# The gated expert rows of a token summed on TensorE alone, with a diagonal of gates for each of the eight picks

## The diff under test

All eight picks of a chunk are gated on TensorE with diagonals, and the shared expert's rows go into the same accumulation as a matmul with the identity: nine matmuls for each of eight channel tiles. VectorE reads the group from PSUM, scales it by the condition's factor and adds it to `X` in one operation; ScalarE's scaling, GpSimd's addition, VectorE's four gated sums and the separate turn of `sums` are gone. GpSimd makes 32 diagonals instead of 16. The first group stands ahead of the decode group, and the group of the next chunk ahead of the mean of a chunk. The gates `gk` lie elsewhere, since the diagonals take their place. In the routing `PK` is 4 instead of 5, so one one-hot of each 128 tokens moves from GpSimd to VectorE. Semaphores that nobody waits for any more are left out of the diff.

```diff
@@ -303,7 +303,7 @@
         top = view(OB, 2320, TT * 8, "p (t k) -> p t k", t=TT)
         idxf = view(OB, 2360, TT * 8, "p (t k) -> p t k", t=TT)
         posk = view(OB, 2400, TT * 8, "p (t k) -> p t k", t=TT)
-        gk = view(OB, 2440, TT * 8, "p (t k) -> p t k", t=TT)
+        gk = view(work, 16288, TT * 8, "p (t k) -> p t k", t=TT)
         tilek = view(OB, 2480, TT * 8, "p (t k) -> p t k", t=TT)
         slotk = view(OB, 2520, TT * 8, "p (t k) -> p t k", t=TT)
...
@@ -363,7 +362,7 @@
         gated = view(work, 12416, 2 * D, "p (b c t) -> p b c t", b=2, c=KC)
         pdec = view(work, 14464, D)
         lnr2 = view(work, 15488, 4 * LW, "p (b r t) -> p b r t", b=2, r=2)
-        NPE = 4
+        NPE = TOPK
         diag = view(OB, 0, 4 * NPE * P, "p (t k n) -> p t k n", t=4, k=NPE)
         gkd, dsel = view(tiny, 0, 1), view(tiny, 8, DEC)
         mg = [view(work, at, KC * HALF, "p (c t) -> p c t", c=KC) for at in (13840, 6000)]
@@ -405,7 +404,7 @@
             eng.wait_ge(s_hd[0], 48)
             eng.wait_ge(s_hd[1], 32)
 
-        PK = 5
+        PK = 4
 
         def visits(i, big, small, k):
 
@@ -807,7 +806,6 @@
             sp.dma_start(pdec[0:DEC * TOPK, :], yrows[SEQ * TOPK:NT * TOPK, :]).then_inc(s_f1[4], 16)
             for t in range(4):
                 if t == 3:
-                    sp.wait_ge(s_cmb, TOPK - NPE)
                     sp.wait_ge(s_pa, 1)
                 sp.dma_start(picks[t % 3].rearrange("p k d -> p (k d)"),
                              yrows[t * P * TOPK:(t + 1) * P * TOPK, :].rearrange("(p k) d -> p (k d)", k=TOPK)).then_inc(s_f1[t], 16)
@@ -1175,34 +1173,34 @@
                                        shWD[:, f, hf * 512:(hf + 1) * 512], start=(f == 0), stop=(f == 1))
                     mm.then_inc(t_y, 1)
 
+            def gated_turn(t):
+                pe.wait_ge(s_f1[t], 16)
+                pe.wait_ge(s_dg, t + 2)
+                if t < 2:
+                    pe.wait_ge(t_yc, 2 * TT)
+                else:
+                    pe.wait_ge(s_f3, t)
+                for m in range(KC):
+                    o = ps[:, 2 * (t % 2) + m // 4, m % 4 * P:(m % 4 + 1) * P]
+                    pe.matmul(o, sums[t][:, m * P:(m + 1) * P], ident, start=True, stop=False)
+                    for k in range(NPE):
+                        mm = pe.matmul(o, picks[t % 3][:, k, m * P:(m + 1) * P], diag[:, t, k, :], start=False, stop=(k == NPE - 1))
+                mm.then_inc(s_pa, 1)
+
+            gated_turn(0)
             pe.wait_ge(s_f1[4], 16)
-            pe.wait_ge(s_dg, 1)
-            pe.wait_ge(t_yc, 2)
             for m in range(KC):
                 part, o = slice(m * P, (m + 1) * P), ps[:, 6, m * DEC:(m + 1) * DEC]
                 pe.matmul(o, pdec[0:DEC * TOPK, part], dsel[0:DEC * TOPK, :], start=True, stop=False)
                 mm = pe.matmul(o, sums[4][0:DEC, part], ident[0:DEC, 0:DEC], start=False, stop=True)
             mm.then_inc(s_f2, 1)
-            for t in range(4):
-                pe.wait_ge(s_f1[t], 16)
-                pe.wait_ge(s_dg, t + 2)
-                if t < 2:
-                    pe.wait_ge(t_yc, 2 * TT)
-                else:
-                    pe.wait_ge(s_ea, t - 1)
-                for m in range(KC):
-                    for k in range(NPE):
-                        mm = pe.matmul(ps[:, 2 * (t % 2) + m // 4, m % 4 * P:(m % 4 + 1) * P], picks[t % 3][:, k, m * P:(m + 1) * P],
-                                       diag[:, t, k, :], start=(k == 0), stop=(k == NPE - 1))
-                mm.then_inc(s_pa, 1)
+            for t in range(3):
+                gated_turn(t + 1)
                 if t:
                     variance_pe(pe, t - 1)
-                pe.wait_ge(s_cmb, (TOPK - NPE) * (t + 1))
-                pe.wait_ge(s_f3, t + 1)
-                for m in range(KC):
-                    mm = pe.transpose(ps[:, 4 + m // 4, m % 4 * P:(m % 4 + 1) * P], sums[t][:, m * P:(m + 1) * P], ident)
-                mm.then_inc(s_f2, 1)
                 mean_pe(pe, t)
+            variance_pe(pe, 2)
+            mean_pe(pe, 3)
             variance_pe(pe, 3)
 
 
@@ -1384,17 +1382,14 @@
                     act.wait_ge(t_y, 2 * j + hf + 1)
                     act.activation(sums[t][0:rows, hf * 512:(hf + 1) * 512], ps[0:rows, 2 * (j % 2) + hf, :], ACT.Copy)\
                        .then_inc(t_yc, 1)
-            for t in range(4):
-                act.wait_ge(s_pa, t + 1)
-                since(act, s_xa, t - 1)
-                for m in range(KC):
-                    ins = act.activation(gated[:, t % 2, m, :], ps[:, 2 * (t % 2) + m // 4, m % 4 * P:(m % 4 + 1) * P], ACT.Copy,
-                                         scale=md[:, G2 + m, 0:1])
-                ins.then_inc(s_ea, 1)
+            for t in range(3):
                 if t:
                     deviation_act(act, t - 1)
                     affine_act(act, t - 1)
                 square_act(act, t)
+            deviation_act(act, 2)
+            square_act(act, 3)
+            affine_act(act, 2)
             deviation_act(act, 3)
             affine_act(act, 3)
 
@@ -1484,11 +1479,6 @@
                 for k in range(NPE):
                     ins = pool.tensor_scalar(diag[:, t, k, :], ident, gk[:, t, k:k + 1], None, ALU.mult)
                 ins.then_inc(s_dg, 1)
-            pool.wait_ge(s_laf, KC)
-            for t in range(4):
-                x = X[:, :, t * P:(t + 1) * P]
-                pool.wait_ge(s_ea, t + 1)
-                pool.tensor_tensor(x, x, gated[:, t % 2, :, :], ALU.add).then_inc(s_xa, 1)
             for p in range(4):
                 gate(pool, "pool", s_ga[p], nq * 16 + (32 if p == 0 else 16))
 
@@ -2058,31 +2048,28 @@
                         gate(dve, "dve", s_y, visits(i, 2, 1, k) + (7 + hf))
                         dve.tensor_copy(yb[:, k % 2, hf * 512:(hf + 1) * 512], ps[:, 3 if k % 2 else 4 + hf, :]).then_inc(s_yc, 1)
 
+            def resid_sums(t):
+                dve.wait_ge(s_pa, t + 1)
+                for m in range(KC):
+                    x = X[:, m, t * P:(t + 1) * P]
+                    ins = dve.scalar_tensor_tensor(out=x, in0=ps[:, 2 * (t % 2) + m // 4, m % 4 * P:(m % 4 + 1) * P], scalar=md[:, G2 + m, 0:1],
+                                                   in1=x, op0=ALU.mult, op1=ALU.add)
+                ins.then_inc(s_f3, 1)
+
             dve.wait_ge(s_laf, KC)
+            resid_sums(0)
             dve.wait_ge(s_f2, 1)
             dec = view(tiny, 64, KC * DEC, "p (c b) -> p c b", c=KC)
             dve.tensor_tensor(dec, ps[:, 6, 0:KC * DEC].rearrange("p (c b) -> p c b", c=KC), md[:, G2:G2 + KC, 1:NCOND], ALU.mult).then_inc(s_fy, 1)
             dve.wait_ge(s_fy, 1)
             dve.tensor_tensor(X[:, :, SEQ:NT], X[:, :, SEQ:NT], dec, ALU.add).then_inc(s_f3, 1)
-            for t in range(4):
-                dve.wait_ge(s_f1[t], 16)
-                dve.wait_ge(t_yc, 2 * t + 4)
-                for k in range(NPE, TOPK):
-                    n = (TOPK - NPE) * t + k - NPE
-                    if k > NPE:
-                        dve.wait_ge(s_cmb, n)
-                    dve.scalar_tensor_tensor(out=sums[t], in0=picks[t % 3][:, k, :], scalar=gk[:, t, k:k + 1],
-                                             in1=sums[t], op0=ALU.mult, op1=ALU.add).then_inc(s_cmb, 1)
+            for t in range(3):
                 if t:
                     normalize_dve(dve, t - 1)
-                dve.wait_ge(s_f2, t + 2)
-                dve.wait_ge(s_xa, t + 1)
-                for m in range(KC):
-                    x = X[:, m, t * P:(t + 1) * P]
-                    ins = dve.scalar_tensor_tensor(out=x, in0=ps[:, 4 + m // 4, m % 4 * P:(m % 4 + 1) * P], scalar=md[:, G2 + m, 0:1],
-                                                   in1=x, op0=ALU.mult, op1=ALU.add)
-                ins.then_inc(s_f3, 1)
                 centre_dve(dve, t)
+                resid_sums(t + 1)
+            normalize_dve(dve, 2)
+            centre_dve(dve, 3)
             normalize_dve(dve, 3)
             dve.wait_ge(s_ln, 12)
             g, b = S("ln2_g"), S("ln2_b")
```

More of the change, by code:

```diff
@@ L278, in decoder_step @@
         s_gd, s_dg = sem("decode_gates"), sem("gate_diagonals")
-        s_pa, s_ea, s_xa = sem("gated_turned"), sem("gated_scaled"), sem("gated_added")
+        s_pa = sem("gated_turned")
         s_f2, s_f3, s_f4 = sem("ff_transposed"), sem("ff_resid"), sem("y_stored")
@@ L354, in decoder_step @@
         ida = view(work, 16280, 4).bitcast(I32)
-        gkk = view(work, 16288, TT * TOPK, "p (t k) -> p t k", t=TT)
         assert 16288 + TT * TOPK <= 16480
```

## The program it belongs to

```python
    w = jnp.take_along_axis(scores, idx, axis=1)
    w = w / jnp.sum(w, axis=-1, keepdims=True) * ROUTED_SCALE
    gates = jnp.einsum('nk,nke->ne', w, jax.nn.one_hot(idx, N_EXPERTS, dtype=jnp.float32)).astype(h.dtype)
    ...
    routed, _ = lax.scan(expert, jnp.zeros_like(t), (w_exp_gate, w_exp_up, w_exp_down, gates.T))
    shared = (jax.nn.silu(t @ w_sh_gate) * (t @ w_sh_up)) @ w_sh_down
    return (routed + shared).reshape(B, L, D)
    ...
        ffn = _moe(h, w_router[l], router_bias[l], w_exp_gate[l], w_exp_up[l], w_exp_down[l],
                   w_sh_gate[l], w_sh_up[l], w_sh_down[l])
        x = _layernorm(DN_ALPHA * x + g2 * ffn, ln2_g[l], ln2_b[l])
```

## Baseline

| | |
|---|---|
| time, median of 3 (lowest to highest) | 1845.16 us (1844.14 to 1849.97) |
| profiled execution: its own time, its span | 1849.65 us, 1847.8 us |
| mean granted TensorE clock (share of 2.4 GHz) | 0.962 |
| busy share of the span: TensorE, VectorE, ScalarE, GpSimd | 92%, 31%, 25%, 16% |
| chain that ended last, by engine | TensorE 71%, DMA 11%, VectorE 9%, ScalarE 5%, issue 2%, GpSimd 2% |

### Its profile

The page is one execution under the profiler, slowest core; times in us unless marked ns, Lnnn a source line. Parts: engine busy times, 40 slices in busy tenths (PEclk is TensorE's granted clock), DMA queues, the critical chain, the costliest instruction groups (busy, mean ns, idle before and its releaser), DMA issues.

```text
span 1847.8 us, 26405 instructions
## 1 busy us (share of the span) xinstructions
PE 1705.9 (92%) x8996; PEld 1132.6 (61%) x8996; DVE 579.9 (31%) x1489; ACT 458.7 (25%) x1040; POOL 302.6 (16%) x493
## 2 busy tenths in 40 slices
PE   5999789999999899799999599999999999999975
PEld 2854468577858788588887445455444544444575
DVE  1213750586048734200136711111111111111144
ACT  1314651464145433200002111111111111111223
POOL 0000110022001100000000722222222222222311
PEclk8999989999999999899999699999999999999987
DMA  9113441211120099454011489999999999998441
GB/s 397 78 46 131 176 162 46 92 48 43 55 92 3 9 401 342 167 231 167 22 69 47 158 337 411 416 404 400 397 408 403 401 397 394 369 386 351 196 195 35
DMA packets 57197, 410.31 MB, mean 222 GB/s; under 512 B 12955, under 2 KB 18716, under 8 KB 29986
## 3 DMA queue, kind: packets, MB, share of 16 engines
q1 hardware_dynamic: 36210, 365.65, 49.9%
q0 software_dynamic: 19184, 42.58, 6.0%
q10 hardware_dynamic: 1728, 1.05, 0.2%
HBM read 391.79 MB, written 42.07 MB: 235 GB/s over the span
## 4 chain that ended last, share of the span: by engine, by line
PE 71%; DMA 11%; DVE 9%; ACT 5%; issue 2%; POOL 2%; SPq 0%; POOLq 0%; ACTq 0%; DVEq 0%
PE ps L957 12%; PE ps L1116 11%; PE ps L916 9%; DMA arena<-wexp 8%; PE ps L894 6%; PE ps L1121 5%; PE ps L1140 5%; PE ps L1147 3%; PE ps L997 3%; DMA arena<-wq 2%; PE ps L865 2%; PE ps L1195 2%; DVE arena L1606 2%; ACT arena L625 2%; PE ps L1102 2%
## 5 line engine op out<-in xcount | busy, mean ns | idle before, releaser
L1116 PE MATMUL ps<-arena 128*128 128x512 f32 x592 | 266.0, 603 | 10.5 <-DMA arena<-wexp 9.1
L1116 PEld LDWEIGHTS ps<-arena 128*128 128x128 f32 x592 | 111.2, 193 | 151.9 <-issue 151.9
L916 PE MATMUL ps<-Hb,arena 128*128 128x260 f32 x768 | 173.5, 390 | 0.0
L916 PEld LDWEIGHTS ps<-Hb,arena 128*128 128x128 f32 x768 | 148.8, 194 | 24.1 <-ACT arena L1251 0.5
L2050 DVE TENSOR_TENSOR arena<-ps,arena 128x256 f32<-128x256 f32 x73 | 26.2, 359 | 418.4 <-ACT arena L1365 418.4
L1469 POOL DMA_INDIRECT yrows<-arena x72 | 74.6, 1036 | 429.7 <-issue 429.7
L957 PE MATMUL ps<-Hb,arena 128*128 128x260 f32 x512 | 124.0, 397 | 14.6 <-DMA arena<-wq 14.1
L1121 PE MATMUL ps<-arena 128*64 128x256 f32 x1152 | 132.3, 382 | 1.5 <-issue 0.9
L1140 PE MATMUL ps<-arena 128*128 128x512 f32 x288 | 129.6, 592 | 0.0
L2059 DVE COPY arena<-ps 128x512 f32<-128x512 f32 x108 | 74.7, 692 | 152.1 <-PE ps L1140 105.8
L957 PEld LDWEIGHTS ps<-Hb,arena 128*128 128x128 f32 x512 | 100.8, 198 | 32.5 <-DMA arena<-wq 14.8
(11 more groups left out here) (339 smaller groups left out, 2262.9 us busy)
## 6 DMA issues: line engine op xcount, KB each, us to landing
arena<-wexp SPq DMA_DIRECT2D x73, 2048.0 KB, 16.2
arena<-wq SPq DMA_DIRECT2D x44, 2048.0 KB, 8.5
arena<-wexp SPq DMA_DIRECT2D x72, 1024.0 KB, 19.4
arena<-yrows SPq DMA_DIRECT2D x4, 4096.0 KB, 18.8
arena<-st_in SPq DMA_DIRECT2D x8, 1024.0 KB, 10.1
Xb<-vs POOLq DMA_DIRECT2D x16, 512.0 KB, 9.8
st_out<-arena SPq DMA_DIRECT2D x8, 1024.0 KB, 9.4
Xb<-xT SPq DMA_DIRECT2D x2, 2080.0 KB, 17.6
```

The source lines that it names most:

```text
L916: mm = pe.matmul(ps[:, bank, 0:HALF], ring[:, q % 4, a, c, :], H[:, c, halves[b][0]:halves[b][1]], start=(c == 0), stop=(c == KC - 1))
L1116: mm = pe.matmul(ps[:, 0, :], xe[:, 0, c, :], GU[k % 4][:, c, :], start=(c == 0), stop=(c == KC - 1))
```

## A guess before measuring

It took the hops between engines to bound the stage behind the expert loop, the bound then moving to TensorE. A tail loss of about 5.5 us less about 2 us won in routing gave +3.5: 1848.7 us, range 1843 to 1855.

## On the chip

New time over old: 1.0039, so close to no change.

The changed kernel took 1853.65 us (median of six runs, 1851.34 to 1855.17) against 1846.07 us before: a ratio of 1.0039, with a 95% interval from 1.0024 to 1.0055. The change made the kernel slower by 7.6 us; the forecast was 3.5 us, 1848.7 us in a range from 1843 to 1855. The measured time lies in the range, near its upper end and on the side to which the forecast leaned.

A forecast was written before the change was run, and what follows sets the result against it.

The forecast's parts named there:

- the four engines worked in series on each chunk: Behind the expert loop, TensorE, ScalarE, GpSimd and VectorE work in series per 128-token chunk, 19.9 us each; their hops bound it.
- a group would take 16.1 us and a chunk 20.0: Behind the expert loop, a group's 144 records take 16.1 us; with mean and variance a chunk costs TensorE 20.0 us.
- the last mean would start 7.3 us later: At the end of the tail, the last mean starts near 1836 us instead of 1828.7.
- the four groups and the sums among and right behind them: TensorE's tail from near 1748.7 us: groups 64.4, decode group 5.8, five sums 9.8, clock dip 2.4, ending at 1831.1 us.
- 2.5 of waiting: Behind the last group, TensorE waits 2.5 us for squares.
- a variance of 2.0: Behind the last group and the wait for squares, a variance takes 2.0 us before the last mean.
- the clock's dip behind the decode matmuls: TensorE's slower clock behind the decode matmuls costs 2.4 us, as the first group shows before the change (9.75 against 7.31).
- the decode group 5.0 instead of 5.8: The decode group's matmuls on TensorE in the tail take 5.8 us (1747.96 to 1753.73 in the kernel before).
- five mean and variance sums: TensorE's five mean and variance sums in the tail take 9.8 us, at 1.95 us each.
- a busier TensorE would give back 2 us of the last two sums: At the end of the tail, a busier TensorE may return 2 us of the last two sums' 4.0 us each.
- the routing would win 2 us: In the routing, GpSimd makes 20 one-hots instead of 25, 1.04 us each; about 2 us of these 5.2 remain as gain.
- The feared case: The clock dip holds through all four groups, which cost 88 us instead of 67, giving a time near 1870 us.

## Review

### Why the prediction was right in its mechanism and short in its sum

The main cause of the loss: gating four more picks of every chunk on TensorE costs about 27 us, and taking away the hops between engines (points at which one waits for another's result on the same chunk) gives back only about 20. Both were measured apart. The tail from the shared rows to the end of the span, by what TensorE gates and whether ScalarE's scaling, GpSimd's addition and the separate turn stand between:

| tail, us (median time of the kernel, us) | hops kept | hops gone |
|---|---|---|
| four picks on TensorE | 117.3 (before, 1846) | 104.2 (1829.36) |
| eight picks on TensorE | 144.5 (1874.78) | 124.0 (the change, 1853.65) |

With the hops kept, the four picks add 27.2 us; with the hops gone 19.8, since there the kernel with four picks waits 6.2 us for VectorE before its first group, 5.4 more than the changed kernel, and runs the decode group behind it 1.5 us slower. Taking away the hops saves 20.5 us with eight picks and 13.1 with four. The change goes down one column and across one row of this table, 27.2 - 20.5 = 6.7 us of loss, and the routing wins about 2 back. The tail of the kernel before repeats: with its routing alone altered it took 117.2 us. "Hops gone" includes the new order, in which the next group runs ahead of a chunk's mean; the two were not run apart.

- **That the four engines worked in series on each chunk** was right: TensorE waited 22.1 us in four waits for VectorE's residual, and with eight picks and the hops kept it still waited 22.3 us. One item among the hops was wrong: VectorE's four gated sums were counted as one, but they were finished 2.3 to 3.8 us before TensorE turned them, in the first chunk at 1759.56 us for a turn at 1763.32. So moving them to TensorE saved no wait. The rows of the kernel before:

```profile
1754.32 5.24 DVE L2074 SCALAR_TENSOR_TENSOR Hb<-arena,OB,Hb 128x1024 f32<-128x1024 f32 x4
1763.32 1.04 PE L1203 MATMUL ps<-cst,Hb 128*128 128x128 f32 x8
```

- **That a group would take 16.1 us and a chunk 20.0, so that the bound only moves to TensorE** was right: 16.1 us and 19.7 us measured, against 19.9 before. The price was read from the distance of two starts at the fully granted clock, 7.15 us for 64 records, 0.112 us each.
- **That the last mean would start 7.3 us later** was short by about 2 us. The forecast's own terms (1831.1 us for the four groups and the sums among and right behind them, 2.5 of waiting, a variance of 2.0) give 1835.6 us, 6.9 us later, which it rounded to 1836. Counted from the start of the shared rows the last mean starts 107.3 us after (1728.49 to 1835.79), where the terms give 105.1 (1730.51 to 1835.6). The terms that failed lie behind the last group: 2.5 us were put for the wait for squares, read from the kernel before, where ScalarE had sat idle for 4.25 us before them; it took 5.1 us, since in the new order 3.2 us of scaling the chunk before for the output stand ahead of those squares. The variance behind it, put at 2.0 us, took 3.6 at a granted clock of 0.50. With the squares put first the wait fell to 3.1 us, which still held VectorE's normalizing of the chunk before, ahead of the centring that the squares need; the variance still took 3.45 us at its slow pace. Too much had been put elsewhere: the clock's dip behind the decode matmuls cost 1.7 us instead of 2.4, the decode group 5.0 instead of 5.8, and five mean and variance sums 8.9 instead of 9.8 (each was counted with its full 1.95 us, but the next work starts 1.79 us behind it). So part of the closeness is luck: 4.2 us too little stood against 2.3 us too much.
- **That a busier TensorE would give back 2 us of the last two sums** was right in its net: from the last mean's start to the end of the span it was 19.1 us and is 16.7. The two sums, 3.99 us each before, took 2.31 and 2.12, which is 3.5 us; about 1.1 went again, 0.4 in a longer wait for the last squares (2.9 us instead of 2.5) and the rest behind the last variance, where 3.2 us of output scaling on ScalarE stand ahead again. The tail as a whole lost 6.7 us where 5.5 were forecast; 6.9 less 2 would have been 4.9.
- **That the routing would win 2 us** was right: 2.1 us between the traces, and with this part of the change alone the kernel took 1843.57 us instead of 1846.63 (a ratio of 0.9985, 0.9974 to 0.9996).
- **The feared case, the slow pace in all four groups,** did not come: of the second group only the first tile ran slowly (3.32 us against 1.95), the first, third and fourth not at all.

The net of tail and routing is 4.6 us, and the traces differ by 4.7. The medians differ by 7.6, with an interval from 4.4 to 10.2 us. In the six traces the stretch ahead of the routing's first slots ends between 1015.8 and 1020.5 us and the expert loop takes 679.2 to 682.6 us, though none of the changes is aimed at either, so single executions differ by microseconds for other reasons. Whether the 3 us between 4.6 and 7.6 are more than that was not settled.

The timeline of ScalarE shows the queue that the forecast missed. First the kernel before, where the last squares found ScalarE idle, then the changed kernel: the scaling of chunk 1 (L579) ahead of the squares of chunk 2 (L568).

```profile
1834.05 1.11 ACT L569 ACTIVATE arena<-Xb 128x1088 f32<-128x1088 f32 x1 [4.25 <-DVE Xb L712]
```

```profile
1828.03 3.18 ACT L579 ACTIVATE Xb<-Xb,sml 128x128 f32<-128x128 f32 x8 [2.28 <-DVE Xb L719]
1831.12 1.04 ACT L568 ACTIVATE arena<-Xb 128x1024 f32<-128x1024 f32 x1
```

### What to carry to other kernels

Work moved to an engine to save hops must be priced against the period of the stage, not against the hops alone: here removing the hops was worth 20 us, and moving half of the gating as well cost 27. Ask first whether the work stood in the chain at all: VectorE's half had been finished before anyone waited for it. Two parts of one change are best run apart: keeping VectorE's half of the gating while removing the hops took 1829.36 us, 0.95% faster than the kernel before. And where software pipelining leaves the last steps behind the last group, read what stands in the other engines' queues ahead of them.

### What the runs showed of the hardware

The granted clock of TensorE in four stretches of the changed kernel: the first group, the decode group, the first 3.7 us of the second group, and the variance behind the long wait (length in us; busy us and instructions of TensorE, its weight loads, VectorE, ScalarE and GpSimd; then the granted clock, DMA share and GB/s).

```profile
1746.80:1763.00 16.20, 16.20 (x144) 16.12 (x144) 0.00 (x0) 0.00 (x0) 4.45 (x8) 1.00 1.04 443
1763.00:1768.10 5.10, 5.10 (x34) 4.73 (x33) 2.16 (x8) 0.00 (x0) 0.00 (x0) 1.00 0.92 347
1768.10:1771.80 3.70, 3.70 (x19) 3.70 (x19) 0.45 (x2) 0.00 (x0) 0.00 (x0) 0.54 0.98 425
...
1832.20:1835.80 3.60, 3.59 (x17) 3.59 (x18) 0.00 (x0) 0.00 (x0) 0.00 (x0) 0.50 0.49 146
```

Behind 5.1 us of decode matmuls with 8 columns each, which the trace counts as fully busy, the granted clock was 0.54 over the next 3.7 us (mostly the 1.2 GHz level); behind the 5.1 us wait it was 0.50 over 3.6 us (the 1.2 GHz level). The Trainium skill, "TensorE: Matmul & The Clock Gate", section "What's actually happening", says that the gate goes by how busy TensorE has been recently. The trace agrees for the wait; for the decode matmuls the busy share of the trace alone would not have told of the fall.

GpSimd's `tensor_scalar` on 128x128 took 0.592 us for each of the 32 diagonals, one operation each, and 0.78 us at its fastest, 2.4 us at its slowest, for the 20 one-hots with two operations each. What lengthened the slow ones was not tried.
